# Mixture-of-experts dispatch: the gate table and the first row gather are moved across a stage border, and idle matrix products are added

## The chip, the cores and the metric

The kernel runs as one program on one core of one Trainium2 chip. The metric is the device time of an execution in microseconds; the median of several executions is compared. Times within the kernel come from one profiled execution, counted from the start of its span.

## The reference, cut to what matters

The layer mixes 1024 tokens of width 1024 (a recurrent branch and an attention branch, one output projection), and then runs a mixture of experts: a router picks 4 of 32 experts for each token, and each expert is a clamped SwiGLU with 1024 x 2048 and 1024 x 1024 weights. Only the second part is touched by the change.

```python
logits = (xt @ w_router + b_router).astype(f32)
top_vals, top_idx = lax.top_k(logits, TOP_K)
gates = jax.nn.softmax(top_vals, axis=-1)
...                                     # assignments sorted by expert, padded to blocks
def expert_block(args):
    x_blk, e = args
    gu = x_blk @ w_gate_up[e] + b_gate_up[e]
    g = jnp.minimum(gu[:, :D_EXPERT], SWIGLU_LIMIT)
    u = jnp.clip(gu[:, D_EXPERT:], -SWIGLU_LIMIT, SWIGLU_LIMIT)
    act = (u + 1.0) * (g * jax.nn.sigmoid(SWIGLU_ALPHA * g))
    return act @ w_down[e] + b_down[e]
...
y = ys.reshape(-1, D)[dest].astype(f32) * gate_sorted[:, None]
out = jax.ops.segment_sum(y, token, num_segments=T)
```

## The kernel before, in words

The program has stages A to E (and G, a second form of E that is skipped at run time here). Each stage is a block in which the five engines (TensorE as PE, VectorE as DVE, ScalarE as ACT, GpSimd as POOL, SyncE as SP) run their own instruction streams and meet at its end: every engine drains, and none starts the next stage before all have arrived (these records stand at line L1326, the `with ExitStack()` of stage D).

Stage C ends with the router. Stage D, `stage_d`, is the dispatch. VectorE counts tokens per expert, gives each of the 4096 assignments (32 columns x 128 partitions) a place among up to 49 work items of 256 rows, and splits the place into a low part (128 values) and a high part (98 values). For each batch of 8 columns it writes the one-hot tables `one_hi` and `one_lo` and `val_row = one_hi * row number`; 32 small products `one_lo x val_row` into `p_row` (L1529) then place the token numbers. From them come `m.rows_in` (rows to gather) and `m.rows_out` (rows to add to). After that it does the same with the softmax gates: `ex_hi` and `ex_lo` (two f16 halves), eight multiplications into `val_gate` (L1493, L1494), 32 products into `p_gate` (L1534), and two instructions that make `m.gates` (L1502, L1503). Meanwhile POOL copies the first two columns of `rows_in` and issues two indirect gathers of 128 rows each into `first_rows` (L1402), which is the same memory as `rows` of stage E. SP loads the first three weight slots (2 MB each, L1391). PE runs 28 idle products (L1525) ahead of `p_row`.

Stage E, `stage_e(fast=True)`, runs over work items sorted by class of width (256, 192, 184, ... 96 rows). For each item it computes 8 chunks of gate/up (48 products each) and 4 chunks of down. Every weight chunk is split into a high f16 part by ACT (`split_hi`, L1862) and a low one by VectorE (`split_lo`, L1984). Item 0's rows are transposed on PE (`turn_rows`, L2146: 4 groups of 4), and turned into x_hi by ACT (L1869) and x_lo by DVE (L2004). Head of the stage: each engine loads three numbers into registers (`count` L1686 and two borders, L1651). SP starts slots 3 to 5 (L1701). POOL clears small tiles, `y_t` and `y_rows`, and then gathers the rows of item 1 (L1779, L1783). PE turns the rows, runs 4 idle products (L2177), and then meets `by_class`:

```python
with eng.If(early[-1] > 0):       # L1670: classes 256 and 192; their loops are in here
    ...
lo = early[-1]
for v in range(EARLY, NV):        # one loop body for each width; a body is unrolled
    hi = border(eng, v)           # L1651
    one_class(lo, hi, WIDTHS[v])  # If L1665, Fori L1666
```

No item has width 256 or 192 in this data: item 0 has width 184, so the branch at L1670 is taken, over two unrolled bodies. Stage G is skipped in the same way at L1693.

The body's first instruction on PE is `pe.wait_ge(x_out_s, NP * (i + 1))` (L2205), which wants all x_lo parts; chunk c wants `lo_s` of its split. VectorE's split of chunk 4 stands behind `clip_gate(0)` (L2035), which wants chunk 0's products.

Of the kernel before, what the change touches and what calls it, by code (L numbers as in the profile page):

```python
# [21 lines left out]
P = 128  # L22
# [1293 lines left out]
def stage_d(nc, m, a):  # L1316
# [7 lines left out]
    BATCH = 4  # L1324
    UP = 2.0 ** 15
    with ExitStack() as ctx:  # L1326
        place = [16 * NSLOT * KIB]
        gaps = [(112 * KIB, 124 * KIB), (144 * KIB, 152 * KIB)]

        def at(name, shape, dt):  # L1330
            n = 2 if dt == F16 else 4
            for s_ in shape[1:]:
                n *= s_
            off = place[0]
            for lo, hi in gaps:
                if off < hi and off + n > lo:
                    off = hi
            place[0] = off + -(-n // 64) * 64
            assert place[0] <= 186 * KIB - 8 * KIB or off >= 181 * KIB or place[0] <= 180 * KIB
            return nc.alloc_sbuf_tensor_at("D_" + name, shape, dt, offset=m.base + off)  # L1340

        def sem(name):
# [13 lines left out]
        ex_hi, ex_lo = at("ex_hi", [P, TK], F16), at("ex_lo", [P, TK], F16)  # L1356
        low_part = at("low_part", [P, SLOTB], F32)
        raw, far, ids_f, sums_f = (at(n, [P, SLOTB], F32) for n in ("raw", "far", "ids_f", "sums_f"))
        one_lo = at("one_lo", [P, NG, P, GROUP], F16)
        one_hi = at("one_hi", [P, NG, SLOTB, GROUP], F16)  # L1360
        bd_rows = at("bd_rows", [E_, D], F32)
        val_row = at("val_row", [P, NG, SLOTB, GROUP], F16)
        val_gate = at("val_gate", [P, NG, 2, SLOTB, GROUP], F16)
# [6 lines left out]
        p_gate = ctx.enter_context(nc.psum_tensor("D_p_gate", [P, 2, SLOTB], F32))  # L1370
# [5 lines left out]
        gap_s, ex_s, pos_mm, row_s, row_mm, gate_s, gate_mm = (sem(n) for n in (  # L1376
            "gap_s", "ex_s", "pos_mm", "row_s", "row_mm", "gate_s", "gate_mm"))
        bias_in, bias_mm, bias_s = sem("bias_in"), sem("bias_mm"), sem("bias_s")
        eid_s, eid_mm, items_s = sem("eid_s"), sem("eid_mm"), sem("items_s")
        rows_in_s, zeroed, idx_s = sem("rows_in_s"), sem("zeroed"), sem("idx_s")  # L1380
# [12 lines left out]
        @block.gpsimd  # L1393
        def _(pool):
            token_max = pool.to_reg(S - 1)
            pool.memset(m.first_rows[:], 0.0).then_inc(zeroed, 1)
            pool.wait_ge(zeroed, 1)
            pool.wait_ge(rows_in_s, 1)
            pool.tensor_copy(m.first_idx[:], m.rows_in[:, 0:NB]).then_inc(idx_s, 1)
            pool.wait_ge(idx_s, 1)  # L1400
            for b in range(NB):
                pool.indirect_dma_start(m.first_rows[:, b, :], None, m.h2_d,  # L1402
                                        bass.IndirectOffsetOnAxis(ap=m.first_idx[:, b:b + 1], axis=0),
                                        bounds_check=token_max, oob_is_err=False).then_inc(m.gathered, 16)
# [9 lines left out]
        def _(dve):  # L1414
# [50 lines left out]
            def spread(q, n):  # L1465
                return q[:, GROUP * g:GROUP * (g + BATCH)].rearrange("p (a n) -> p a n", n=GROUP).unsqueeze(2).to_broadcast(
                    [P, BATCH, n, GROUP])

# [3 lines left out]
            for g in range(0, NG, BATCH):  # L1472
# [10 lines left out]
                                          op0=ALU.mult, op1=ALU.mult))  # L1483
            dve.wait_ge(row_mm, 1)
# [3 lines left out]
            dve.tensor_copy(m.rows_in[:], ids_f[:]).then_inc(rows_in_s, 1)  # L1488
            step(dve.tensor_copy(ex_hi[:], ex_q))
            step(dve.tensor_tensor(ex_lo[:], ex_q, ex_hi[:], ALU.subtract))  # L1490
            for g in range(0, NG, BATCH):
                at_g = slice(g, g + BATCH)
                dve.tensor_tensor(val_gate[:, at_g, 0], one_hi[:, at_g], spread(ex_hi[:], SLOTB), ALU.mult)  # L1493
                dve.tensor_tensor(val_gate[:, at_g, 1], one_hi[:, at_g], spread(ex_lo[:], SLOTB), ALU.mult).then_inc(gate_s, 1)  # L1494
            step(dve.tensor_tensor(sums_f[:], ids_f[:], m.spare[:].rearrange("p a b -> p (a b)"), ALU.min))
            step(dve.tensor_copy(m.rows_out[:], sums_f[:]))
            step(dve.tensor_copy(m.bounds[:], upto[0:1, :, E_ - 1]))
            last_wide = WIDTHS.index(HALVES)
            step(dve.scalar_tensor_tensor(out=m.n_wide[:], in0=upto[0:1, NV - 1, E_ - 1:E_], scalar=-1.0,
                                          in1=upto[0:1, last_wide, E_ - 1:E_], op0=ALU.add, op1=ALU.min))  # L1500
            dve.wait_ge(gate_mm, 1)
            step(dve.tensor_scalar(low_part[:], p_gate[:, 1, :], 1.0 / UP, None, ALU.mult))  # L1502
            step(dve.scalar_tensor_tensor(out=m.gates[:], in0=p_gate[:, 0, :], scalar=1.0 / UP, in1=low_part[:],  # L1503
                                          op0=ALU.mult, op1=ALU.add))

        @block.tensor
        def _(pe):
# [18 lines left out]
            for q in range(TK):  # L1526
                g, n = q // GROUP, q % GROUP
                pe.wait_ge(row_s, g // BATCH + 1)
                ins = pe.matmul(p_row[:], one_lo[:, g, :, n], val_row[:, g, :, n], start=q == 0, stop=q == TK - 1)  # L1529
            ins.then_inc(row_mm, 1)  # L1530
            for q in range(TK):
                g, n = q // GROUP, q % GROUP
                pe.wait_ge(gate_s, g // BATCH + 1)
                ins = pe.matmul(p_gate[:], one_lo[:, g, :, n], val_gate[:, g, :, :, n], start=q == 0, stop=q == TK - 1)  # L1534
            ins.then_inc(gate_mm, 1)


NSLOT = 6
FIRST_SLOTS = 3
# [12 lines left out]
def stage_e(nc, m, a, fast):  # L1552
# [21 lines left out]
    with ExitStack() as ctx:  # L1574
# [48 lines left out]
        cleared, gone_s, warm_s = sem("cleared"), sem("gone_s"), sem("warm_s")  # L1623
        peak_s, fold_s, ln2_in, judge_s, bad_s, bad_mm = (sem(n) for n in (
# [14 lines left out]
        def x_bank(g, first):  # L1639
            return p_d[g - 2] if first and g >= 2 else p_t[g % 2]  # L1640
# [135 lines left out]
        def _(pool):  # L1776
# [27 lines left out]
            def run():  # L1804
# [6 lines left out]
                if fast:  # L1811
                    pool.sem_inc(cleared, 1)
                    pool.sem_inc(idx_s, 1)
                    pool.sem_inc(gone_s, 1)
                else:
                    pool.memset(rows[:], 0.0).then_inc(cleared, 1)
                    pool.wait_ge(cleared, 1)
                    gather(0, 1)
# [6 lines left out]
                pool.memset(y_t[:], 0.0).then_inc(yt_s, FREE)  # L1825
                pool.wait_ge(yt_s, FREE)
                pool.memset(y_rows[:], 0.0).then_inc(y_rows_s, FREE)
                pool.wait_ge(y_rows_s, FREE)
                pool.sem_inc(gate_s, FREE)
                pool.sem_inc(up_s, FREE)  # L1830
# [29 lines left out]
        def _(act):  # L1860
# [25 lines left out]
            def run():  # L1886
                if fast:
                    act.wait_ge(w_in[slot(0)], 16)
                    split_hi(0, 0)
                for g in range(NP):  # L1890
                    x_part(0, g, CHUNK, True)
                if fast:
                    for c in range(1, RI):
# [80 lines left out]
        def _(dve):  # L1974
# [31 lines left out]

            n_items = count(dve)
            early = early_borders(dve)

            def run():  # L2010
                if fast:
                    dve.memset(total_all[:], 0.0).then_inc(fold_s, 1)
# [3 lines left out]
                    split_lo(1, 0, 0, True)  # L2016
                    for g in range(NP):
                        x_part(0, g, CHUNK, True)
                    for c in range(1, RI):
# [116 lines left out]
        def _(pe):  # L2136
# [29 lines left out]

            def run():
                turn_rows(0, 0, CHUNK)
                turn_rows(0, 1, CHUNK)
                n_items = count(pe)  # L2170
                early = early_borders(pe)
                turn_rows(0, 2, CHUNK)
                turn_rows(0, 3, CHUNK)
                if fast:

                    for _ in range(4):
                        pe.matmul(p_u[1][:].rearrange("p a n -> p (a n)"), m.ident_b[:],  # L2177
                                  m.ident_b[:].unsqueeze(1).to_broadcast([P, 4, P]), start=True, stop=True)
# [85 lines left out]
def build(nc, a, stages="ABCDEF"):  # L2264
# [60 lines left out]
    m.first_idx = at("first_idx", [P, NB], U32, 202 * KIB + 192)  # L2325
# [46 lines left out]
```

## Time and profile before

| what | value |
|---|---|
| median of 3 executions | 1894.41 us (1893.99 to 1896.55) |
| span of the profiled execution | 1890.9 us |
| stage D, from first to last instruction | 549.9 to 580.7 us |
| stage E, first instruction | 581.6 us |
| first product of item 0 | 591.5 us |
| PE busy over the span | 1792.1 us (95%) |
| DVE, ACT, POOL busy | 75%, 66%, 23% |
| HBM read and written | 466.96 and 47.19 MB |

The execution's own time is its span and what lies around it: the three executions are some 3.5 us longer than the span. "Idle before" is the time in which an engine waited, and "<-" names what released it; sequencer records (PEldq, DVEq, POOLq) are those of the part of an engine that fetches instructions, waits on semaphores and branches, ahead of the engine proper. A landing is counted from the start of the issuing instruction.

### The profile page before, as it was taken

Reading aid. Unit: us, or ns where it says so; the run is one execution under the profiler, and the core shown is the slowest. Engines: PE = TensorE matmul, PEld = TensorE weight load, DVE = VectorE, ACT = ScalarE, POOL = GpSimd, SP = SyncE. Lnnn points to the kernel's source line nnn. Section 1 sums busy time; section 2 is a strip of 40 time slices with the busy share of each in tenths; the row PEclk is TensorE's granted clock in tenths of the full one; section 3 lists DMA queues with packets and bytes.
Section 4 is the critical chain, followed back from the end, with each engine's and each line's share of the span. In section 5 each row is a group of like instructions: output and inputs, shape, how many; then the busy total and the mean of one; then the engine's idle time right before and its main releaser. Section 6 shows DMA issues by size and latency. Waiting matters only on the chain.

```text
span 1890.9 us, 54214 instructions
## 1 busy us (share of the span) xinstructions
PE 1792.1 (95%) x21982; PEld 1645.4 (87%) x21982; DVE 1427.3 (75%) x2714; ACT 1252.4 (66%) x1661; POOL 429.0 (23%) x304
## 2 busy tenths in 40 slices
PE   8999988988987999999999999999999999999996
PEld 7777765667866999999999999998999899999996
DVE  5553647765357888888888889999999977767755
ACT  6565337873114777777777888778887876657654
POOL 4000000001003111111112322323233334434433
PEclk9999999999987999999999999999999999999998
DMA  5211001004539889999999999999999999999993
GB/s 152 56 45 45 23 28 41 1 1 151 175 120 346 287 297 306 307 308 328 321 323 321 335 327 345 324 349 341 352 366 351 359 357 372 373 375 375 367 374 111
DMA packets 251409, 479.08 MB, mean 253 GB/s; under 512 B 17312, under 2 KB 38096, under 8 KB 251264
## 3 DMA queue, kind: packets, MB, share of 16 engines
q1 hardware_dynamic: 231040, 443.59, 64.8%
q0 software_dynamic: 20256, 33.94, 8.2%
q8 instruction: 77, 1.26, 0.3%
q14 instruction: 36, 0.29, 0.0%
HBM read 466.96 MB, written 47.19 MB: 272 GB/s over the span
## 4 chain that ended last, share of the span: by engine, by line
PE 40%; DVE 11%; issue 11%; ACT 6%; DVEq 0%; ACTq 0%; POOLq 0%; POOL 0%
PE E_p_d L2200 6%; DVE E_w_lo L1984 6%; PE E_p_g L2188 4%; PE E_p_g L2190 4%; PE E_p_g L2191 4%; PE E_p_u L2190 4%; PE E_p_u L2188 4%; PE E_p_u L2191 4%; PE E_p_d L2188 3%; PE E_p_d L2191 3%; PE E_p_d L2190 3%; ACT E_w_hi L1862 3%; DVE E_up L2042 2%; PE E_p_t L2146 2%; PE E_p_t L2161 2%
## 5 line engine op out<-in xcount | busy, mean ns | idle before, releaser
L1984 DVE SCALAR_TENSOR_TENSOR E_w_lo<-E_w_st,E_w_hi 128x2048 f16<-128x2048 f32 x348 | 794.8, 2284 | 28.8 <-ACT E_w_hi L1862 27.4
L1862 ACT ACTIVATE E_w_hi<-E_w_st 128x2048 f16<-128x2048 f32 x348 | 661.4, 1906 | 25.4 <-PEq L1326 24.2
L2188 PE MATMUL E_p_g<-E_x_hi,E_w_hi 128*128 128x128 f16 (+9 forms) x2048 | 368.7, 223 | 4.2 <-DVE E_w_lo L1984 4.0
L2190 PE MATMUL E_p_g<-E_x_lo,E_w_hi 128*128 128x128 f16 (+9 forms) x2048 | 368.6, 223 | 1.5 <-issue 1.5
L2188 PE MATMUL E_p_u<-E_x_hi,E_w_hi 128*128 128x128 f16 (+9 forms) x2048 | 366.9, 222 | 2.1 <-DVE E_w_lo L1984 2.1
L2191 PE MATMUL E_p_g<-E_x_hi,E_w_lo 128*128 128x128 f16 (+9 forms) x2048 | 368.6, 223 | 0.0
L2190 PE MATMUL E_p_u<-E_x_lo,E_w_hi 128*128 128x128 f16 (+9 forms) x2048 | 366.8, 222 | 0.0
L2191 PE MATMUL E_p_u<-E_x_hi,E_w_lo 128*128 128x128 f16 (+9 forms) x2048 | 366.8, 222 | 0.0
L2188 PE MATMUL E_p_d<-E_a_hi,E_w_hi 128*128 128x128 f16 (+7 forms) x1408 | 280.1, 230 | 21.8 <-DVE E_a_lo L2059 17.9
L2190 PE MATMUL E_p_d<-E_a_lo,E_w_hi 128*128 128x128 f16 (+7 forms) x1408 | 280.1, 230 | 0.0
L2191 PE MATMUL E_p_d<-E_a_hi,E_w_lo 128*128 128x128 f16 (+7 forms) x1408 | 280.0, 230 | 0.0
L1797 POOL DMA_INDIRECT out<-E_y_rows,E_idx_out x66 | 153.0, 2317 | 485.1 <-ACT E_y_rows L1880 464.1
L2188 PEld LDWEIGHTS E_p_g<-E_x_hi,E_w_hi 128*128 128x128 f16 x2048 | 201.1, 98 | 6.1 <-DVE E_w_lo L1984 4.9
L2188 PEld LDWEIGHTS E_p_u<-E_x_hi,E_w_hi 128*128 128x128 f16 x2048 | 200.4, 98 | 2.8 <-DVE E_w_lo L1984 2.8
L2191 PEld LDWEIGHTS E_p_g<-E_x_hi,E_w_lo 128*128 128x128 f16 x2048 | 201.1, 98 | 1.8 <-issue 1.7
L2190 PEld LDWEIGHTS E_p_g<-E_x_lo,E_w_hi 128*128 128x128 f16 x2048 | 201.1, 98 | 0.7
L2190 PEld LDWEIGHTS E_p_u<-E_x_lo,E_w_hi 128*128 128x128 f16 x2048 | 200.4, 98 | 0.4
L2191 PEld LDWEIGHTS E_p_u<-E_x_hi,E_w_lo 128*128 128x128 f16 x2048 | 200.4, 98 | 0.0
L2188 PEld LDWEIGHTS E_p_d<-E_a_hi,E_w_hi 128*128 128x128 f16 x1408 | 139.0, 99 | 27.7 <-DVE E_a_lo L2059 17.8
L2200 PE MATMUL E_p_d<-E_a_f,E_w_st 128*128 128x112 f32 (+1 forms) x1280 | 150.2, 276 | 6.5 <-DVE E_a_f L2052 6.4
L2200 PEld LDWEIGHTS E_p_d<-E_a_f,E_w_st 128*128 128x128 f32 x1280 | 146.0, 192 | 10.1 <-issue 6.1
L2190 PEld LDWEIGHTS E_p_d<-E_a_lo,E_w_hi 128*128 128x128 f16 x1408 | 139.1, 99 | 0.7
(408 smaller groups left out, 3293.3 us busy)
## 6 DMA issues: line engine op xcount, KB each, us to landing
E_w_st<-in_w_gate_up SPq DMA_DIRECT2D x130, 2048.0 KB, 10.8
E_w_st<-in_w_down SPq DMA_DIRECT2D x64, 2048.0 KB, 10.8
A_w_st<-in_w_in SPq DMA_DIRECT2D x20, 512.0 KB, 3.9
A_x_rows<-in_x SPq DMA_DIRECT2D x8, 512.0 KB, 8.0
C_x_res<-in_x SPq DMA_DIRECT2D x8, 512.0 KB, 4.6
x_rows<-C_x SPq DMA_DIRECT2D x8, 512.0 KB, 5.1
out<-C_x SPq DMA_DIRECT2D x8, 512.0 KB, 5.9
h_rows<-C_h SPq DMA_DIRECT2D x8, 512.0 KB, 4.4
```

The costliest lines, as they stand in the source:

```text
L1797: pool.indirect_dma_start(a.out[0], bass.IndirectOffsetOnAxis(ap=idx_out[:, b:b + 1], axis=0), y_rows[:, b, :], None, bounds_check=token_m ...
L1862: act.activation(w_hi[r][:], staged(c), ACT.Copy, scale=SW).then_inc(hi_s if c < NG else down_hi_s, 1)
L1984: dve.scalar_tensor_tensor(out=w_lo[r][:], in0=staged(c), scalar=SW, in1=w_hi[r][:], op0=ALU.mult, op1=ALU.subtract, accum_out=total[:, c: ...
L2042: ins = dve.tensor_scalar(up[j % 2][:, h, 0:w], p_u[j % 2][:, h, 0:w], bias[:, 8 + 2 * j + h:9 + 2 * j + h], S1 * (LIMIT + 1.0), ALU.add, ...
L2146: ins = pe.transpose(bank[:, q // 2, (q % 2) * P:(q % 2 + 1) * P], rows[:, g // 2, k * P:(k + 1) * P], m.ident[:])
L2161: ins = pe.transpose(p_t[j % 2][:, b, h * P:(h + 1) * P], y_t[:, 2 * j + h, b * P:(b + 1) * P], m.ident[:])
L2188: pe.matmul(o_, wh, hi[:, k, 0:w], start=h == 0 and k == 0, stop=False, skip_group_check=True)
L2190: pe.matmul(o_, wh, lo[:, k, 0:w], start=False, stop=False, skip_group_check=True)
L2191: ins = pe.matmul(o_, wl, hi[:, k, 0:w], start=False, stop=k == KT - 1, skip_group_check=True)
L2200: ins = pe.matmul(banks[:, h, 0:w], staged(c)[:, k, h * P:(h + 1) * P], x[:, k, 0:w], start=h == 0 and k == 0, stop=k == KT - 1, skip_grou ...
```

## The change

Stage D now ends after the token numbers; `ex_hi` and `ex_lo`, `m.bounds` and `m.n_wide` are computed ahead of the wait for `p_row`. The eight `val_gate` multiplications, the 32 `p_gate` products and the two instructions that make `m.gates` move into the head of stage E, and so do the first two gathers (through the ordinary `gather(0, 1)`). The gate tables are shared tiles at addresses that E's `y_t`, `y_rows`, `gate` and `a_f` use later, which puts POOL's clearing of `y_rows` and `y_t` behind `gate_mm`. Four idle products follow each of the first three batches of `p_row`, and 6 + 8 + 8 idle products stand in PE's head of stage E where 4 stood. ACT splits two chunks ahead of the x parts, not one. `p_gate` lies in `p_d[0]`, and the first x parts 2 and 3 use `p_u`.

```diff
@@ stage_d, GpSimd
-            token_max = pool.to_reg(S - 1)
             pool.memset(m.first_rows[:], 0.0).then_inc(zeroed, 1)
             pool.wait_ge(zeroed, 1)
-            pool.wait_ge(rows_in_s, 1)
-            pool.tensor_copy(m.first_idx[:], m.rows_in[:, 0:NB]).then_inc(idx_s, 1)
-            pool.wait_ge(idx_s, 1)
-            for b in range(NB):
-                pool.indirect_dma_start(m.first_rows[:, b, :], None, m.h2_d, ...)
@@ stage_d, VectorE
+            step(dve.tensor_copy(ex_hi[:], ex_q))
+            dve.tensor_tensor(ex_lo[:], ex_q, ex_hi[:], ALU.subtract)
+            dve.tensor_copy(m.bounds[:], upto[0:1, :, E_ - 1])
+            dve.scalar_tensor_tensor(out=m.n_wide[:], ...)
             dve.wait_ge(row_mm, 1)
...
-            for g in range(0, NG, BATCH):
-                dve.tensor_tensor(val_gate[:, at_g, 0], one_hi[:, at_g], spread(ex_hi[:], SLOTB), ALU.mult)
-                dve.tensor_tensor(val_gate[:, at_g, 1], one_hi[:, at_g], spread(ex_lo[:], SLOTB), ALU.mult)
...
-            dve.wait_ge(gate_mm, 1)
-            step(dve.tensor_scalar(low_part[:], p_gate[:, 1, :], 1.0 / UP, None, ALU.mult))
-            step(dve.scalar_tensor_tensor(out=m.gates[:], ...))
@@ stage_d, TensorE
                 ins = pe.matmul(p_row[:], one_lo[:, g, :, n], val_row[:, g, :, n], ...)
+                if n == GROUP - 1 and g % BATCH == BATCH - 1 and g < NG - 1:
+                    for _ in range(4):
+                        pe.matmul(p_warm[:], m.ident_b[:], ...)
-            for q in range(TK):
-                ins = pe.matmul(p_gate[:], one_lo[:, g, :, n], val_gate[:, g, :, :, n], ...)
@@ stage_e, GpSimd
                 if fast:
                     pool.sem_inc(cleared, 1)
-                    pool.sem_inc(idx_s, 1)
-                    pool.sem_inc(gone_s, 1)
+                pool.wait_ge(cleared, 1)
+                gather(0, 1)
                 pool.iota(idx_out[:], ...)
...
-                pool.memset(y_t[:], 0.0).then_inc(yt_s, FREE)
+                pool.sem_inc(gate_s, FREE)
+                pool.sem_inc(up_s, FREE)
+                if fast:
+                    pool.wait_ge(gate_mm, 1)
                 pool.memset(y_rows[:], 0.0).then_inc(y_rows_s, FREE)
+                pool.memset(y_t[:], 0.0).then_inc(cleared, 1)
+                if fast:
+                    pool.wait_ge(gates_made, 1)
+                pool.sem_inc(yt_s, FREE)
@@ stage_e, ScalarE
-                    act.wait_ge(w_in[slot(0)], 16)
-                    split_hi(0, 0)
+                    for c in range(2):
+                        act.wait_ge(w_in[slot(c)], 16)
+                        split_hi(c, c)
@@ stage_e, VectorE
+                    gate_parts(0)
+                    gate_parts(BATCH)
                     ...                       # four small memsets
                     split_lo(1, 0, 0, True)
+                    gate_parts(2 * BATCH)
+                    gate_parts(3 * BATCH)
                     for g in range(NP):
                         x_part(0, g, CHUNK, True)
+                    dve.wait_ge(gate_mm, 1)
+                    dve.tensor_scalar(m.low_part[:], p_gate[:, 1, :], 1.0 / UP_GATE, None, ALU.mult)
+                    dve.scalar_tensor_tensor(out=m.gates[:], ...).then_inc(gates_made, 1)
@@ stage_e, TensorE
-                turn_rows(0, 0, CHUNK)
-                turn_rows(0, 1, CHUNK)
-                n_items = count(pe)
-                early = early_borders(pe)
-                turn_rows(0, 2, CHUNK)
-                turn_rows(0, 3, CHUNK)
                 if fast:
-                    for _ in range(4):
-                        pe.matmul(p_u[1][:]..., m.ident_b[:], ...)
+                    keep_warm(6)
+                    n_items = count(pe)
+                    early = early_borders(pe)
+                    place_gates(0)
+                    place_gates(BATCH)
+                    keep_warm(8)
+                    for g in range(NP):
+                        turn_rows(0, g, CHUNK)
+                    place_gates(2 * BATCH)
+                    place_gates(3 * BATCH)
+                    keep_warm(8)
```

`gate_parts(g)` is the pair of `val_gate` multiplications of one batch; `place_gates(g0)` waits for that batch and runs its 8 products into `p_gate`, and the last one signals `gate_mm`; `keep_warm(n)` is n idle products of 512 columns into `p_g[1]`.

## Rows read from the trace of the kernel before

**Rows 1.** Busy time by stretch: engines, then PEclk, DMA share and GB/s.

```profile
591.00:600.00 9.00, 6.93 (x45) 6.55 (x46) 5.14 (x11) 4.14 (x4) 3.19 (x2) 0.50 1.05 388
600.00:625.00 25.00, 25.00 (x314) 24.98 (x313) 21.54 (x39) 15.32 (x16) 5.02 (x3) 1.00 1.02 370
...
1600.00:1800.00 200.00, 194.82 (x2992) 192.10 (x2990) 147.62 (x295) 127.78 (x165) 84.96 (x42) 1.00 1.05 372
```

**Rows 2.** Chain that ended last, 540 to 680 us: start, length, what.

```profile
589.13 2.22 DVE E_w_lo L1984 x2
...
594.62 1.54 issue
```

**Rows 3.** Sequencer branches of PE at L1670 and L1693: count, ns, start.

```profile
L1670 PEldq COMPARE_BRANCH  x1: 6259/6259/6259, 583.9 to 583.9; - x1
...
L1693 PEldq COMPARE_BRANCH  x1: 3567/3567/3567, 1886.9 to 1886.9; - x1
```

**Rows 4.** Timeline, end of stage D: start, us, engine, line, what.

```profile
572.36 0.26 DVE L1485 COPY D_raw<-D_p_row 128x98 f32<-128x98 f32 x1 [0.44 <-PE D_p_row L1529]
...
573.32 0.17 DVE L1489 CAST D_ex_hi<-D_ex 128x32 f16<-128x32 f32 x1
...
573.75 0.57 DVE L1493 TENSOR_TENSOR D_val_gate<-D_one_hi,D_ex_hi 128x784 f16<-128x784 f16 x1
...
574.34 1.46 POOL L1402 DMA_INDIRECT first_rows<-h_rows,first_idx  x1 [0.57 <-POOL first_idx L1399]
...
574.86 5.12 PE L1534 MATMUL D_p_gate<-D_val_gate,D_one_lo 128*128 128x196 f16 x32 [2.61 <-DVE D_val_gate L1494]
...
577.87 0.21 DVE L1496 CAST rows_out<-D_sums_f 128x98 uint32<-128x98 f32 x1
...
580.39 0.26 DVE L1503 SCALAR_TENSOR_TENSOR gates<-D_p_gate,D_low_part 128x98 f32<-128x98 f32 x1
```

**Rows 5.** Sequencer records of the end of stage D, line L1326.

```profile
L1326 POOLq DRAIN  x1: 6807/6807/6807, 574.6 to 574.6; - x1
...
L1326 DVEq DRAIN  x1: 10/10/10, 580.9 to 580.9; - x1
```

**Rows 6.** Timeline, head of stage E.

```profile
581.66 1.07 PE L2146 MATMUL E_p_t<-ident,E_rows 128*128 128x128 f32 x8 [1.68 <-PEq L1326]
...
583.86 1.97 PE L2146 MATMUL E_p_d<-ident,E_rows 128*128 128x128 f32 x8 [1.13 <-issue]
583.87 0.13 POOL L1819 IOTA E_idx_out<- 128x2 uint32 x1 [6.74 <-issue]
...
585.62 1.91 PE L2177 MATMUL E_p_u<-ident_b 128*128 128x512 bf16 x4
...
589.47 2.79 POOL L1783 DMA_INDIRECT E_rows<-h_rows,E_idx_in  x1 [0.80 <-POOL E_idx_in L1779]
...
600.50 0.73 DVE L2035 TENSOR_SCALAR E_gate<-E_p_g,E_bias 128x184 f32<-128x184 f32 x2 [4.36 <-PE E_p_g L2191]
```

**Rows 7.** Landings of the two gathers of `first_rows` (L1402).

```profile
DMA to landing us min/median/max: 5.2/5.5/5.8
```

**Rows 8.** Landings of stage E's first two gathers (L1783), issued 589.5 and 592.6.

```profile
DMA to landing us min/median/max: 9.6/9.6/9.6
...
DMA to landing us min/median/max: 8.4/8.4/8.4
```

**Rows 9.** Landings of weight slots 3 to 5 (L1701), issued 582.4 to 583.5.

```profile
DMA to landing us min/median/max: 9.4/15.5/21.3
```

**Rows 10.** PE's sequencer at the loop end of item 0 (L1666).

```profile
L1666 PEldq ALU_OP  x1: 32/32/32, 644.4 to 644.4; - x1
```

**Rows 11.** Timeline of PE: the last products of item 0.

```profile
645.51 0.60 PE L2161 MATMUL E_p_t<-ident,E_y_t 128*128 128x128 f32 x4
```

**Rows 12.** Busy time by stretch of 1 us, columns as in rows 1.

```profile
582.00:583.00 1.00, 0.73 (x7) 0.49 (x5) 0.00 (x0) 1.00 (x1) 0.00 (x0) 0.97 0.00 0
583.00:584.00 1.00, 0.14 (x1) 0.15 (x2) 0.12 (x3) 1.00 (x3) 0.13 (x1) 0.50 0.19 45
```

More of the change, by code:

```diff
@@ L1323, in stage_d @@
     NG = TK // GROUP
[L1324 to L1325 removed]
+    UP = UP_GATE
     with ExitStack() as ctx:
         place = [16 * NSLOT * KIB]
[L1328 removed]
+        gaps = [(112 * KIB, 124 * KIB)]
         def at(name, shape, dt):
@@ L1623, in stage_e @@
         cleared, gone_s, warm_s = sem("cleared"), sem("gone_s"), sem("warm_s")
+        val_gate_s, gate_mm, low_part_s, gates_made = (sem(n) for n in ("val_gate_s", "gate_mm", "low_part_s", "gates_made"))
         peak_s, fold_s, ln2_in, judge_s, bad_s, bad_mm = (sem(n) for n in (
@@ L1639, in x_bank @@
         def x_bank(g, first):
-            return p_d[g - 2] if first and g >= 2 else p_t[g % 2]
+            return p_u[g - 2] if first and g >= 2 else p_t[g % 2]
+        SLOTB, N_PAIRS = NB * (ITEMS + 1), T * TOPK // GROUP
+        p_gate = p_d[0][:, :, 0:SLOTB]
         def halves(w):
@@ L1892, in run @@
                 if fast:
-                    for c in range(1, RI):
+                    for c in range(2, RI):
                         act.wait_ge(w_in[slot(c)], 16)
@@ L2165, in _, with keep_warm, place_gates @@
             any_items = None if fast else count(pe)
-            def run():
-                turn_rows(0, 0, CHUNK)
-                turn_rows(0, 1, CHUNK)
-                n_items = count(pe)
-                early = early_borders(pe)
-                turn_rows(0, 2, CHUNK)
-                turn_rows(0, 3, CHUNK)
-                if fast:
-                    for _ in range(4):
-                        pe.matmul(p_u[1][:].rearrange("p a n -> p (a n)"), m.ident_b[:],
-                                  m.ident_b[:].unsqueeze(1).to_broadcast([P, 4, P]), start=True, stop=True)
+            def keep_warm(n):
+                for _ in range(n):
+                    pe.matmul(p_g[1][:].rearrange("p a n -> p (a n)"), m.ident_b[:],
+                              m.ident_b[:].unsqueeze(1).to_broadcast([P, 4, P]), start=True, stop=True)
+            def place_gates(g0):
+                pe.wait_ge(val_gate_s, g0 // BATCH + 1)
+                for q in range(GROUP * g0, GROUP * (g0 + BATCH)):
+                    g, n = q // GROUP, q % GROUP
+                    ins = pe.matmul(p_gate, m.one_lo[:, g, :, n], m.val_gate[:, g, :, :, n], start=q == 0,
+                                    stop=q == GROUP * N_PAIRS - 1, skip_group_check=True)
+                if g0 == N_PAIRS - BATCH:
+                    ins.then_inc(gate_mm, 1)
+            def run():
+                if fast:
+                    keep_warm(6)
[9 more added lines that the diff above has]
+                    keep_warm(8)
+                else:
+                    for g in range(NP):
+                        turn_rows(0, g, CHUNK)
+                    n_items = count(pe)
+                    early = early_borders(pe)
                 def body(i, w):
```

69 lines of the change are left out of this document (32 added, 37 removed).

## The prediction

> **What bounds the kernel now.** I read the busy time by stretch first. From 600 us to the end of stage E PE is the bound: 25.00 of 25 us busy at a granted clock of 1.00, and still 194.8 of 200 us in the narrow items late in the stage, where the DMA engines are full too [rows 1]. The reader is to see that nothing there waits for the head of the stage; a weight load is started when a slot comes free, so it moves with PE's work. What the head wins or loses is therefore carried to the end one for one. The change is worth what it does to one moment: the end of item 0's chunk 0, at 600.3 us, just ahead of the VectorE instruction that waited 4.36 us for it at 600.50 [rows 6].
>
> In the stretch from 591 to 600 PE is at 0.50, the 1.2 GHz level [rows 1]. Chunk 0's 48 products begin at 591.5 and take 8.8 us, 1.54 us of them a hole with no cause on any other engine [rows 2].
>
> Next, the chain of waits names VectorE's splits before chunk 0 [rows 2]. That is only the record nearest in time. The x parts, all that chunk 0 wants beyond its own split, end at 589.1, where that row begins, and PE starts 2.4 us after. The sequencer's records give the true cause: the branch at L1670, over the two unrolled bodies of the unused widths, is reached at 583.9 and takes 6.26 us, to 590.2 [rows 3]. A border load, a compare and a wait follow, 1.36 us, and that is 591.5. So **the head of stage E is bound by how early PE's sequencer reaches this branch**, and by nothing in the idle time of PE itself. The same kind of branch over stage G costs 3.57 us with the DMA engines idle [rows 3].
>
> The Trainium skill has the rule, in "Runtime: NRT & Kernel Launch", section "Instruction fetch mechanics": prefetch runs straight on, and a taken branch to a page that is not held waits for a DMA fetch. The trace agrees with its 6.26 and 3.57 us. By that rule nothing in front of the branch shortens it and the added straight code costs nothing, so it speaks against a change that puts work ahead of it; the sum below has the same numbers from the rows.
>
> **Stage D's end.** The last VectorE instruction ends at 580.65 [rows 4], its drain is over at 580.92, but POOL's drain lasts from 574.6 to 581.41, until the second gather, issued 1.76 us after the first, has landed [rows 5, 4]; PE starts at 581.66 [rows 6]. Both go. In the new order four small instructions (about 0.65 us together, each 0.15 to 0.2) stand between the scaled softmax (ready at 571.9) and the read of `p_row`, so that read moves from 572.36 to about 572.6. `rows_in` and the two instructions to `rows_out` follow: the place of `ex_hi`, 573.32, plus 0.29 and 0.21 and the shift of 0.2 is 574.0 [rows 4]. With 0.5 us for the meeting (0.27 to the drain's end, 0.2 to the first instruction), **stage E begins at 574.5, 7.1 us earlier**.
>
> The 12 idle products among the `p_row` batches: at the low clock four idle ones take some 1.7 us (1.91 with the last one's tail [rows 6]) and 8 products of 98 columns some 0.65 (half of the 0.16 us that a gate product of 196 columns takes [rows 4]); at the high clock half of both, 1.2 together. VectorE makes a batch's three tables in about 1.7 us. So at the high clock they hide in PE's wait for the tables, and at the low one they push the last batch back by up to 2 us. 28 idle products stand right ahead of them and keep PE busy from 557 to 566, so I take 0.
>
> **Stage E's head.** The gathers now wait for the start of the stage. POOL's three register loads took 2.24 us (581.63 to 583.87) [rows 6]; then 0.2 for the copy and 0.8 before the issue, so the first gather is issued at 577.7. Its issue takes 1.46 us, as the first one did in stage D [rows 4], to 2.79 [rows 6], and 0.3 passes, so the second is issued at 579.5 to 580.8. Landing: 5.2 to 5.8 us in stage D [rows 7], where only the tail of the weight loads was in flight, and 8.4 to 9.6 behind three queued loads in stage E [rows 8]. Here slot 2 and slots 3 to 5 are in flight (SP's loads come 7 us earlier as well). Ends: 584.7 and 590.4. I take 579.7 + 6.6 = **586.3**, nearer to stage D's, since less is queued than at 589. Before, the rows were there at 581.4.
>
> VectorE: the eight multiplications cost 3.8 us (573.75 to 577.6, [rows 4]). They run from 576.7, with the first split between them, and are over at about 583.2, under the gather. With rows landed at once they would cost their 3.8. ACT's two splits end at 578.3, under it too. POOL's memsets and `yt_s` come some 5 us after `gate_mm`; they are wanted only at the end of chunk 0 or later, so 0, and the gather of item 1 has until 628.
>
> PE: 6 idle products at 574.5, 16 gate products as VectorE supplies them (0.16 us each at the low clock, 5.12 for 32 [rows 4]), 8 idle products: over by about 583.5, all before 586.3, so none of it costs. Then come, in order, 16 transposes, 16 gate products, 8 idle products, and the branch. The question is how far ahead of the engine the sequencer gets. At item 0's loop end it was at 644.4 while the item's last four transposes ran from 645.7: some 16 products of 0.08 us and these 4 [rows 10, 11]. So it holds about 20 products ahead. Of the 40 now in front of the branch, 20 must have run first: the 16 transposes and 4 gate products. At the low clock that is 3.9 + 0.65 = 4.5 us (8 transposes took 1.97 [rows 6]), at the high one 1.75 + 0.35 = 2.1. PE has been idle for some 3 us before, after which the clock has fallen in this trace (from 0.97 to 0.50 with 1.6 and 1.1 us of idling around eight transposes [rows 6, 12]), so I take 4.1. Before, 12 products were in front and the branch was reached without any wait.
>
> **Sum.** Branch reached 586.3 + 4.1 = 590.4. Branch time between 3.57 and 6.26 [rows 3]; the weights are still in flight until about 595 (604.8 before, [rows 9], less the 7 us of the start and the gap in DMA traffic of some 3 us that closes), so 5.8: 596.2. Plus 1.36: chunk 0 starts at **597.5, 6.0 us later than 591.5**. Chunk 0 itself: at the high clock its 48 products would take 3.8 in place of 7.2, and the 1.54 hole may shrink with idle DMA engines, so from -4.9 to +0.5. But PE has idled again for 2 to 5 us between its idle products and chunk 0, so the clock has mostly fallen; I take -1.2. The next chunks have their splits (VectorE finishes chunk 3's at about 600, before chunk 0 ends). Net **+4.8 us**. That is in the profiled execution (span 1890.9); carried to the median of 1894.41 it is **1899.2 us**. Ends of the sum: 584.7 + 2.1 + 3.57 + 1.36 = 591.7 and -4.9, or -4.7 us; 590.4 + 4.5 + 6.26 + 1.36 = 602.5 and +0.5, or +11.5 us.
>
> **Rivals.**
> 1. Faster, by the clock. The place is chunk 0. If the idle products carry the 2.4 GHz level over the branch, chunk 0 takes some 4 us in place of 8.8, and if the gather lands at 584.7 and the branch costs 3.57 it starts no later than before: -4.7 us, about 1889.7. [...] For it: 22 idle products. Against it: the queue of about 20 forces a hole at least as long as the branch and 1.4 us less 20 products' time. The Trainium skill, "TensorE: Matmul & The Clock Gate", section "HAM oscillation — how this bites in real kernels", has that gaps in PE's work bring the clock down; by it the idle products help up to the branch and not across it. 12%.
> 2. Within 0.2%. The same path with a mean of cheaper terms (landing 585, branch 4.5, half of chunk 0 at the high clock): 585 + 3 + 4.5 + 1.4 = 593.9, +2.4, less 2: about 1895. For it: the DMA engines are emptier when the branch comes. 28%.
> 3. The late gather: it lands like those of stage E, at 589 to 590. Then the branch is reached at 594, chunk 0 starts at 600 or after: +9, 1903.4. For it: the same queue state, three weight loads behind. 10%.
> 4. The forecast, +2.5 to +7: 50%, 8 of these below +3.8.
>
> A difference of 0.2% is 3.8 us, about what a measurement can tell from no change. Faster 12%, within 36%, slower 52%. The range of 8 in 10 is 1892 to 1904.
>
> **What would show it.** Right: stage E's first instructions at 574 to 575; the second gather issued at about 580 and landed at 585 to 588; PE's branch at L1670 reached 3 to 5 us after the landing, taking 3.6 to 6.3 us; chunk 0's first product at 595 to 600; PE's clock at 0.50 for most of chunk 0. Wrong: the branch reached at once after the landing (a deeper queue), a branch under 3 us, or a granted clock of 1.00 from chunk 0's first product on.

## The result and the profile after

The changed kernel took 1901.29 us (median of 6 runs, 1898.62 to 1902.59) against 1894.2 us (6 runs, 1892.21 to 1898.49): ratio 1.0036, 95% interval 1.0023 to 1.0048. It is slower, by 7.1 us of the medians; 4.8 had been forecast.

The two spans, 1900.8 and 1890.9 us, don't compare as they stand: stage D begins at 554.7 in one and at 549.9 in the other, after identical code. Over the twelve profiles of this study that moment lies anywhere from 548.2 to 554.7, and most of the difference arises in stage B, where the mean granted clock of the stretch from 350 to 400 us was between 0.90 and 1.00. (It is 548.2 to 550.1 in the three profiles of the old form, which are the kernel before, e5 and e11, and 549.5 to 554.7 in the nine of the new one; whether that is chance stays open.) So here all times within the head are counted from stage D's start, and the end mark is the loop end of item 0 on PE's sequencer: 644.4 - 549.9 = 94.5 us before [rows 10], 654.7 - 554.7 = 100.0 after, **+5.5 us**.

Behind the head nothing differs. The end of chunk 0 is taken as the start of the first transpose of `turn_y`, which follows its last product. From there to item 0's loop end it is 44.1 us in eleven of the twelve profiles and 44.2 in e9, with PE idle for 0.2 to 0.3 us of them. From the loop end to the end of the span it is 1245 to 1247 us in all. So the whole head is decided by the moment at which chunk 0 ends, and what it wins or loses is carried to the end one for one, as the prediction had it.

First the sequencer's records of the changed kernel (POOL's drain at stage D's end, the branch over the two unused widths, the loop end); columns are line, engine, count, ns, start.

```profile
L1325 POOLq DRAIN  x1: 41/41/41, 556.7 to 556.7; - x1
...
L1657 PEldq COMPARE_BRANCH  x1: 6363/6363/6363, 596.4 to 596.4; - x1
...
L1653 PEldq ALU_OP  x1: 32/32/32, 654.7 to 654.7; - x1
```

POOL's drain, 6.8 us before [rows 5], is gone, and the branch that was reached at 583.9 [rows 3], 34.0 us after stage D's start, is reached at 596.4, 41.7 us after it. Its length is what it was: 6.36 and 6.26 us.

The timeline of the changed kernel, in the same order as [rows 4, 6]:

```profile
578.95 2.72 PE L2176 MATMUL E_p_g<-ident_b 128*128 128x512 bf16 x6 [2.21 <-PEq L1325]
...
583.50 2.87 POOL L1770 DMA_INDIRECT E_rows<-h_rows,E_idx_in  x1 [0.31 <-issue]
...
592.27 1.97 PE L2152 MATMUL E_p_t<-ident,E_rows 128*128 128x128 f32 x8 [6.48 <-DMA E_rows<-h_rows,E_idx_in]
...
596.62 0.69 DVE L1995 SCALAR_TENSOR_TENSOR E_x_lo<-E_p_u,E_x_hi 128x512 f16<-128x512 f32 x1 [0.16 <-ACT E_x_hi L1859]
...
597.26 1.89 PE L2176 MATMUL E_p_g<-ident_b 128*128 128x512 bf16 x8
```

```profile
604.12 0.33 PE L2215 MATMUL E_p_g<-E_x_hi,E_w_hi 128*128 128x184 f16 x1 [4.97 <-issue]
```

```profile
610.77 0.73 DVE L2041 TENSOR_SCALAR E_gate<-E_p_g,E_bias 128x184 f32<-128x184 f32 x2 [5.68 <-PE E_p_g L2218]
```

Between the transposes at 592.27 and the idle products at 597.26 stand the other eight transposes and 16 gate products. The reader is to see the 4.97 us between the last idle product and chunk 0, ended by "issue", which is by nothing that the profile shows on another engine: all x parts were there at 597.3, and VectorE's split of chunk 0 at 585.5. It is the branch, which lasts from 596.4 to 602.8, and the 1.35 us from its end to the first product. The landings of the two gathers, and the clock before, during and after chunk 0 (columns as in [rows 1]):

```profile
DMA to landing us min/median/max: 8.6/8.7/8.7
```

```profile
592.00:604.00 12.00, 6.87 (x40) 5.59 (x40) 9.28 (x14) 5.99 (x6) 5.34 (x4) 0.78 0.83 301
604.00:610.00 6.00, 5.88 (x41) 5.84 (x42) 1.09 (x5) 3.29 (x3) 2.79 (x2) 0.53 0.94 354
```

### The profile page after: what moved, and what is told of

It reads as the page before. It is cut to its first block, busy times and chain, and to the rows that moved or that the text cites. A ratio compares the mean times of both kernels' runs of the same rounds, so it can differ in the third digit from the quotient of the medians.

```text
span 1900.8 us, 54269 instructions
## 1 busy us (share of the span) xinstructions
PE 1801.0 (95%) x22012; PEld 1649.4 (87%) x22012; DVE 1427.5 (75%) x2714; ACT 1252.2 (66%) x1661; POOL 428.6 (23%) x304
## 4 chain that ended last, share of the span: by engine, by line
PE 39%; issue 12%; DVE 11%; ACT 6%; DMA 0%; DVEq 0%; POOLq 0%; ACTq 0%; POOL 0%
PE E_p_d L2227 6%; DVE E_w_lo L1975 5%; PE E_p_g L2215 4%; PE E_p_g L2217 4%; PE E_p_g L2218 4%; PE E_p_u L2218 4%; PE E_p_u L2217 4%; PE E_p_u L2215 3%; PE E_p_d L2215 3%; PE E_p_d L2218 3%; PE E_p_d L2217 3%; ACT E_w_hi L1852 3%; DVE E_up L2048 2%; PE E_p_t L2152 2%; PE E_p_t L2167 1%
```

## The experiments

Each was timed beside the kernel before, and a ratio is that of the run to the kernel before, with its 95% interval. The median of the kernel before was 1892.54 us beside e1 to e4, 1894.54 beside e5, e11, e6 and e9, and 1894.22 beside e8 and e12. The microseconds expected for e1 to e4 were worked out from 1894.2, so they are 1.7 us high on the scale on which these four were measured. "Head" is the time from stage D's start to item 0's loop end (94.5 us in the kernel before, 100.0 in the changed one).

| run | base | head, us | ratio | interval |
|---|---|---|---|---|
| changed kernel | | 100.0 | 1.0036 | 1.0023 to 1.0048 |
| e1: branch under the gather | changed | 90.6 | 0.9989 | 0.9976 to 1.0001 |
| e2: short queue | changed | 95.3 | 1.0006 | 0.9992 to 1.0020 |
| e3: no idle products in E | changed | 98.3 | 1.0019 | 1.0006 to 1.0032 |
| e4: weights after the rows | changed | 95.8 | 1.0024 | 1.0012 to 1.0035 |
| e5: branch first | before | 94.7 | 0.9994 | 0.9979 to 1.0008 |
| e11: no far branch | before | 89.4 | 0.9968 | 0.9955 to 0.9981 |
| e6: e1 and e4 | changed | 89.8 | 0.9963 | 0.9949 to 0.9976 |
| e9: e6, PE's work rearranged | changed | 89.7 | 0.9952 | 0.9934 to 0.9969 |
| e8: no idle products in D | changed | 100.9 | 1.0045 | 1.0027 to 1.0063 |
| e12: e1 without the last 8 idle products | changed | 95.2 | 1.0008 | 0.9996 to 1.0020 |

One microsecond of the head should be 0.0005 of the ratio. In nine of the eleven rows the difference of the head from 94.5 us lies within the interval. In two it does not: by its head e4 would be at 1.0007 and e9 at 0.9975. A head is read from one profile, and what the rest of the difference is in these two is not shown.

**e1, the branch put under the gather.**

```diff
                     keep_warm(6)
                     n_items = count(pe)
                     early = early_borders(pe)
-                    place_gates(0) ... keep_warm(8)       # 32 + 16 + 16 products
+                    def head():
+                        place_gates(0) ... keep_warm(8)   # the same
...
             with eng.If(early[-1] > 0):
+                head()
                 ...
+            with eng.If(early[-1] < 1):
+                head()
+                eng.nop()
```

> The changed kernel, with PE's branch over the two unused widths taken right after the three register loads, and the gate products, transposes and idle products written behind it (in both arms). Theory (the branch, reached late because 40 products stand in front of it and only about 20 are held, sets chunk 0): the 6.3 us of the branch pass under the gather; chunk 0 starts when the last idle product is done, 6.9 us after the rows land in place of 11.9, so 5 us faster than the changed kernel, and up to 3 more if the clock of 1.00 now reaches into chunk 0: 1893.5 to 1896.5. Rival A (chunk 0 waits for the x parts and the landing alone): they end 5 us after the landing whatever the branch does; then also about -5 to -7, but the after kernel would have had no gap, so its own gap of 5 us contradicts it. Rival B (the loss is the gather's landing and the branch record is only the sequencer waiting for PE): no change, 1901.

Measured: 1890.52 us where the kernel before had 1892.54. The head is 9.4 us shorter than the changed kernel's. The sequencer's record of the branch, and chunk 0's first product and the transposes of `turn_y` that follow its last (timeline of PE):

```profile
L1657 PEldq COMPARE_BRANCH  x1: 6347/6347/6347, 580.7 to 580.7; - x1
```

```profile
596.79 0.24 PE L2224 MATMUL E_p_g<-E_x_hi,E_w_hi 128*128 128x184 f16 x1
...
600.59 0.60 PE L2173 MATMUL E_p_t<-ident,E_y_t 128*128 128x128 f32 x4
```

The branch is as long as ever, now from 580.7 to 587.0, and the rows land at 591.8. Chunk 0 starts right behind the idle products and takes 3.8 us in place of 6.4: PE has no gap before it and its granted clock stays at 1.00. What sets chunk 0 now is PE's own work. From the landing to chunk 0 it runs 16 transposes, 16 gate products and 8 idle products without a gap, 5.0 us, while the x parts are there 1.1 us before. That is less than the 6.9 us expected, since the clock is at 1.00 in the transposes too (0.50 in the changed kernel), and so the head came out 9.4 us shorter where 5 to 8 had been expected. VectorE's splits of chunks 1 to 3 last until 603, but PE does not wait for them. Rival B is out: the record is not a wait for PE.

**e2, the queue ahead of the branch made short.**

```diff
                     place_gates(0); place_gates(BATCH)
                     keep_warm(8)
+                    place_gates(2 * BATCH); place_gates(3 * BATCH)
+                    keep_warm(8)
                     for g in range(NP):
                         turn_rows(0, g, CHUNK)
-                    place_gates(2 * BATCH); place_gates(3 * BATCH)
-                    keep_warm(8)
```

> The changed kernel with all 32 gate products and 16 idle products in front of the transposes: between the landing of the rows and the branch stand 16 transposes alone, which the sequencer can hold. Theory: the branch is reached within 0.3 us of the landing in place of 4.1 us, still takes 6 us, chunk 0 starts 4 us earlier: 1897.3 (1896 to 1899). If the branch time, not its reach, follows PE's products: chunk 0 earlier only by the products taken out of the way, 24 x 0.2 = 3.5 us or nothing. Clock rival: with no idle products after the transposes chunk 0 is as slow as before or slower; it was at 0.50 anyway, so 0.

Measured: 1894.37 against 1892.54 us, head 4.7 us shorter than the changed kernel's. The rows were there at 590.4, and the branch starts at once:

```profile
L1657 PEldq COMPARE_BRANCH  x1: 6205/6205/6205, 590.5 to 590.5; - x1
```

So the 4.1 us between landing and branch were the queue, as the theory had it.

**e3, no idle products in stage E.**

```diff
-                    keep_warm(6)
...
-                    keep_warm(8)
...
-                    keep_warm(8)
```

> The changed kernel without the 22 idle products in the head of stage E (those of stage D stay). Theory: 16 transposes and 16 gate products stand between landing and branch; with about 20 held the branch is reached once 12 transposes have run, 2.9 us after the landing in place of 4.1, so 1.2 us faster: 1900. Clock theory (idle products pay): chunk 0 or the transposes lose time at 0.50 and the kernel is 1 to 3 us slower: 1902 to 1904.

Measured: 1897.27 against 1892.54 us, head 1.7 us shorter. The landing was at 590.3, the branch is reached 3.0 us later; 2.9 had been worked out from a queue of 20.

```profile
L1657 PEldq COMPARE_BRANCH  x1: 6257/6257/6257, 593.3 to 593.3; - x1
```

The idle products of the changed kernel thus cost time in the head and bought none: chunk 0 starts after a gap of 5.0 us with them and of 5.3 without. The intervals of the two ratios overlap, so it is the profile and not the timing that tells them apart.

**e4, weight slots 3 to 5 held back until the rows are there.**

```diff
                 e0 = expert(sp, 0)
+                sp.wait_ge(gathered, 16 * NB)
                 for q in range(FIRST_SLOTS, NSLOT):
                     load(e0, q)
```

> The changed kernel, with SP's loads of weight slots 3 to 5 held back until the first gather has landed. Theory (8.7 us landing is the queue of weight loads): only the tail of slots 0 to 2 is in flight, landing 5.2 to 6 us after the issue, so rows 2.7 to 3.5 us earlier, and all behind them too: 1898 (1896.5 to 1899). The branch then runs into the weight loads as before, 6 us. Rival (the landing is slow for another reason, as the descriptors' writing on POOL): landing stays at 8.7, 1901. If late slots hurt: a wait of ACT for slot 3 at chunk 2 of item 0, slower.

Measured: 1896.0 against 1892.54 us, head 4.2 us shorter. The landings:

```profile
DMA to landing us min/median/max: 4.5/5.4/6.2
```

The second gather lands after 6.2 us in place of 8.7: the queue of weight loads cost 2.5. The other 1.7 us of the head are the branch, reached 3.9 us after the landing in place of 4.1, and chunk 0, which took 5.1 us in place of 6.4. The held loads delay nobody in item 0: from chunk 0's end on it takes the same 44.1 us. The branch still took 6.29 us. The ratio, 1.0024, shows less than the head: its interval overlaps that of the changed kernel.

**e5, the same edit as e1 on the kernel before.**

```diff
-                turn_rows(0, 0, CHUNK); turn_rows(0, 1, CHUNK)
                 n_items = count(pe)
                 early = early_borders(pe)
-                turn_rows(0, 2, CHUNK); turn_rows(0, 3, CHUNK)
-                ... 4 idle products
+                def head():
+                    for g in range(NP):
+                        turn_rows(0, g, CHUNK)
+                    ... 4 idle products
```

> The kernel before with the same edit as e1: PE takes the branch over the two unused widths right after its register loads, and the 16 transposes and 4 idle products stand behind it. Theory (the branch costs 6.3 us of PE's sequencer wherever it stands, and only what runs beside it decides): here the rows have landed when stage E begins, so nothing hides it. The branch is over 8.4 us into the stage (590.0 on the scale of the profile before), transposes and x parts follow (5 us), chunk 0 starts at about 595 to 596 in place of 591.5: 3.5 to 4.5 us slower than before, 1896.5. Rival (the branch is slow because it waits for the products queued ahead of it): with nothing queued it takes well under 1 us and the kernel is 2 to 6 us faster than before.

Measured: 1892.54 against 1894.54, ratio 0.9994, head +0.2 us: no difference, where +4 had been expected. The rival is out as well, since with no product ahead of it the branch is as long as ever:

```profile
L1670 PEldq COMPARE_BRANCH  x1: 6537/6537/6537, 582.2 to 582.2; - x1
```

```profile
594.95 0.25 PE L2200 MATMUL E_p_g<-E_x_hi,E_w_hi 128*128 128x184 f16 x1 [1.21 <-DVE E_x_lo L2010]
...
598.75 0.60 PE L2167 MATMUL E_p_t<-ident,E_y_t 128*128 128x128 f32 x4
```

Chunk 0 did start late, 15.0 us into stage E in place of 9.9. But it took 3.8 us in place of 8.8: the clock was at 1.00, after a gap of 1.2 us in place of 4.0, and the hole inside it had gone. The start of chunk 0 alone is not the price; its clock and the hole weigh as much.

**e11, the kernel before without the branch.** The code of the widths 256 and 192 is left out.

```diff
-            with eng.If(early[-1] > 0):
-                lo = 0
-                for v in range(EARLY):
-                    one_class(lo, early[v], WIDTHS[v])
-                    lo = early[v]
-                eng.nop()
```

> The kernel before without the code of the two widths (256 and 192) that no item of this data has, so that no branch over them is needed. It leaves out what other data would need; the work done here is the same. Theory: chunk 0 waits for the x parts (589.1 on the scale before) in place of the branch, so it starts 2 to 2.4 us earlier; the hole of 1.54 us in chunk 0, a fetch behind the branch, may go too: 2 to 4 us faster, 1889.5. Rival (the x parts or the split set chunk 0, as the chain of waits says): no change.

Measured: 1887.91 against 1894.54 us, ratio 0.9968: 6.1 us faster by the ratio (6.6 by the medians), 2 more than the 2 to 4 expected.

```profile
589.82 0.33 PE L2182 MATMUL E_p_g<-E_x_hi,E_w_hi 128*128 128x184 f16 x1 [1.76 <-DVE E_x_lo L1998]
...
595.37 0.60 PE L2155 MATMUL E_p_t<-ident,E_y_t 128*128 128x128 f32 x4
```

Chunk 0 now waits for the x parts. It starts 7.7 us into stage E in place of 9.9, and takes 5.6 us, without a hole and at the high clock from its middle on. With the branch went the code of two widths, so the code behind it lies elsewhere, and whether the hole went with the branch or with the place of the code is not told apart. Branch and hole together cost the kernel before some 5 to 6 us.

**e6, e1 and e4 together.**

> The changed kernel with both: the branch of PE under the gather (as e1), and weight slots 3 to 5 loaded only once the first gather has landed (as e4). Theory: the rows land 6.2 us after the second gather's issue in place of 8.7, the branch is over before that, and chunk 0 starts 6.9 us after the landing or less: 2.5 us faster than e1, so 1888.0. Second question, the price of the branch when fewer weight loads are in flight: it starts 2.3 us into stage E, while the tail of slots 0 to 2 is landing; if load makes the 6.3 us, it is now between 3.5 and 6.3. Rival: the held loads come late for ACT's split of slot 3 and give the gain back.

Measured: 1887.54 against 1894.54 us, ratio 0.9963, the head 0.8 us shorter than e1's. The second gather landed after 6.0 us, at 588.0, 2.8 sooner than in e1. But PE was busy with gate and idle products, at a clock of 0.50, until it began the transposes at 590.2, so about 2 us of that were lost. The branch was shorter this once:

```profile
L1657 PEldq COMPARE_BRANCH  x1: 4687/4687/4687, 579.7 to 579.7; - x1
...
L1686 PEldq COMPARE_BRANCH  x1: 4712/4712/4712, 1884.8 to 1884.8; - x1
```

The second record is the branch over stage G in the same kernel. With the DMA engines at 0.06 it took 4.71 us, longer than in any other profile. So the shorter first branch is not shown to come from fewer loads in flight.

**e9, the same with PE's work rearranged.** Ahead of the branch 6 idle products, 16 gate products and 14 idle ones; behind it 16 transposes and 16 gate products.

> As e6, and with what PE does arranged around the landing: 16 gate products and 14 idle ones stand ahead of the branch (the sequencer holds them, so they run while it branches), and behind it the 16 transposes, 16 gate products and no idle product. Theory: the branch is reached 4.2 us into stage E and over at 10.5, just as the rows land (10.8); chunk 0 starts when the x parts are done, 4.5 to 5 us after the landing in place of e6's 6.9, with no gap in PE's work before it, so at a clock of 1.00: 1.5 to 2 us faster than e6, 1886.5, and the fastest of all. Clock rival: without idle products between transposes and chunk 0 its products run at 0.50 (3 us slower than e6).

Measured: 1885.79 us against 1894.54, ratio 0.9952. The interval overlaps e6's and the heads are 89.7 and 89.8, so e9 is not told from e6. The branch was reached 4.7 us into stage E and took 6.33 us again. It ended at 588.0, some 0.3 us after the rows were there, and the first transpose follows at once. Chunk 0 starts 6.0 us after that and takes 4.1 us, at a clock of 1.00 without any idle product between the transposes and it; the clock rival is out. PE again works without a gap up to chunk 0: its 16 transposes and 16 gate products take these 6.0 us, since the clock was at 0.50 after 3.0 us of idling. The x parts were there at 593.2, 1.0 us before chunk 0. e6 begins its transposes later after the landing, but runs them, the gate products and 8 idle ones at a clock of 1.00 in 4.9 us, and so the two come to nearly the same head. **Both beat the kernel before and the changed one.**

**e8, no idle products in stage D.**

> The changed kernel without the 12 idle products among the row products of stage D. Theory (they cost nothing at the high clock and buy nothing, since VectorE is read out of p_row 0.4 us after PE is done anyway): within 1 us of the changed kernel, stage D's length within 0.3 us of its 24.2. Rival (they carry the clock into stage E): stage E's first products at 0.50, but they run under the gather, so no time either; a change of more than 2 us would show that I miss something.

Measured: ratio 1.0045, interval 1.0027 to 1.0063, with the changed kernel's 1.0036 inside. Stage D took 24.2 us from its start to PE's first product of stage E, as with them. There they cost nothing and bought nothing that can be seen. But the head is 0.9 us longer than the changed kernel's, and chunk 0 took 7.3 us in place of 6.4, with a hole behind its first product that the changed kernel does not have:

```profile
602.56 0.31 PE L2217 MATMUL E_p_g<-E_x_lo,E_w_hi 128*128 128x184 f16 x1 [1.51 <-issue]
```

The program differs only in the 12 products left out, far ahead of this place.

**e12, e1 without the 8 idle products ahead of chunk 0.**

> e1 (the branch under the gather) without the 8 idle products behind the last gate products. They stand between the x parts' end and chunk 0: in e1 chunk 0 began 1.1 us after the x parts. Theory: chunk 0 starts about 1 us earlier, at a clock of 1.00 as in e1, since the gap left in PE's work is under 1 us; but VectorE's splits of chunks 1 to 3 end no earlier, so 0 to 1 us: 1889.5 to 1890.5 where e1 has 1890.5. Clock rival (idle products pay): chunk 0 falls to 0.50 and the kernel is 2 to 4 us slower than e1.

Measured: 1894.32 against 1894.22 us, ratio 1.0008, and the head 4.6 us longer than e1's. The direction is the clock rival's, its cause is not:

```profile
582.42 0.34 PE L2189 MATMUL E_p_d<-val_gate,one_lo 128*128 128x196 f16 x1 [6.51 <-DVE val_gate L2007]
588.06 2.63 PE L2189 MATMUL E_p_d<-val_gate,one_lo 128*128 128x196 f16 x15 [5.30 <-issue]
```

Chunk 0 took 3.8 us, at the high clock, here too (0.24 us per record, as in e1). What is new is a hole of 5.3 us after one gate product, in straight code just behind the branch. Branch and hole together take PE until 588.1, the gate and idle products that follow until 592.7, and the transposes start 5.6 us after the rows are there, at 587.1. The edit touches nothing ahead of the hole: it takes out eight products that come later, and moves where the code lies.

## Why the prediction was right

By its own steps, counted from stage D's start where the step is a moment:

- **What bounds the head.** Right, and shown: the chain of waits named VectorE, the sequencer's branch did it. e2 takes 24 products out of the queue ahead of the branch and gets 4.7 us of the head back, e1 moves the branch itself under the gather and gets 9.4, and e11 takes it away and the kernel before becomes 6.1 us faster. That the head's loss is carried to the end is shown by the 44.1 us and the 1245 to 1247 us behind chunk 0.
- **Stage D's end.** Predicted 24.6 us into it (574.5 - 549.9), measured 24.2.
- **The gather.** The second issue was forecast 5.2 us into stage E and came at 4.55. The landing is the term that was mis-sized: 6.6 us taken, 8.7 measured. I had put it nearer to stage D's 5.2 to 5.8 [rows 7] because less would be queued than at 589; in fact it behaved like stage E's [rows 8], and e4 shows that slots 3 to 5 make the difference.
- **VectorE's and ACT's moved work.** At nothing, as forecast: VectorE's last multiplication ends at 587.4, 4.9 us before the rows. POOL's clearing comes at 597.5 and stops nobody.
- **Reach of the branch.** 4.1 us after the landing, measured 4.1 (592.3 to 596.4). e3 gave 3.0 with 32 products ahead and e2 0.1 with 16, so a queue of this kind holds at three points. Its size was read a little too large. The transposes of [rows 11] start at 645.51 and not at 645.7, and the trace has 17 products, these four among them, that had not started at 644.4. When the branch is reached, 23 of the 40 products have started in the changed kernel, e4 and e8, and 15 of the 32 in e3: again 17 are left. So 23 products had to start and not 20, at the low clock nearly throughout; that the time came out the same is in part luck.
- **The branch.** 5.8 taken, 6.36 measured. I had counted on emptier DMA engines. They were emptier, at a share of 0.36 and 0.14 in the two stretches from 601 to 603 us, and the branch was no shorter.
- **Chunk 0.** Its start was forecast 23.0 us into stage E and came at 25.2. It took 6.4 us (604.1 to 610.6) where 8.8 less 1.2 had been taken: the hole did not appear, and the clock rose in its last microsecond. These 1.2 us less meet 2.2 us more at the start, of which 1.5 are the landing (2.1 less the 0.65 of the earlier issue) and 0.6 the branch. That the sum came out within a microsecond rests in part on these two misses of opposite sign. No row told whether the hole would come: e8, the same kernel but for 12 products in stage D, has it.
- **Sum.** +4.8 forecast, +5.5 in the trace. The medians differ by 7.1; the 1.6 us between are not explained by the head, and lie within what the stages before D vary by. An execution also takes some time around its span: 1.7 to 1.8 us in the changed kernel, 2.2 to 3.3 in the later executions of the kernel before. If that held here, the spans would differ by some 0.7 us more than the medians. This part is argued, not shown.

The faster rival failed where it was said to: the idle products did not carry the clock over the branch. PE's last one ended at 599.1, and the granted clock was 0.89 from 602 to 603 us and 0.50 from there to chunk 0. Rival 3, the late gather, came half true: its landing of 8.4 to 9.6 us happened, but counted from stage D's start the rows were there at 37.6 us, which is 587.5 on its scale and not 589 to 590. Its 9 us did not come, since the issue was earlier and chunk 0 quicker.

On the fetch in straight code, the Trainium skill ("Runtime: NRT & Kernel Launch", "Instruction fetch mechanics") has that crossing from one block of instructions to the next is mostly hidden. The holes behind the branch, 1.54 us in the kernel before [rows 2], 1.51 us in e8 and 5.3 us in e12, are not hidden. If they are such crossings, that statement does not hold just behind a branch; no run here shows that they are.

## What to carry to other kernels

When the chain of waits ends in "issue" or in a releaser that was done long before, read the sequencer's own records: a taken branch over two unrolled bodies cost 6.3 us here, and it belongs at the start of a wait that exists anyway, not behind the work that follows the wait. Moving a transfer across a stage border takes it out of the drain, but the transfer then meets whatever the new stage queues first; let the small one that everybody waits for go ahead of the large ones. Idle products did not keep the clock over the 5.0 us gap of the branch here, and in front of the branch they lengthened the queue that delays it (1.1 us between the changed kernel and e3). And measure what an idle product or a moved line does to the whole head: a change of twelve products far away made a hole of 1.5 us in e8.

## What the runs showed of the hardware that was not expected

- PE's sequencer goes 17 products ahead of the engine: 17 had not started when it reached the branch in the changed kernel, e3, e4 and e8, and when it reached item 0's loop end in the kernel before. From landing to branch it took 4.1, 3.0 and 0.1 us with 40, 32 and 16 products in between.
- The branch over the two unrolled bodies took 6.21 to 6.54 us in ten of the eleven kernels that have it, and 4.69 once (e6). The branch over stage G took 3.45 to 4.01 us in eleven of the twelve and 4.71 once, in the same e6, with the DMA engines nearly idle (shares of 0.04 in the kernel before and 0.06 in e6). Load alone doesn't sort them: in e9 the first branch took 6.33 us with the DMA engines at 0.59 and 0.28 over its two halves, less than the 0.78 of e6's. What sets its length stays open.
- A second hole can follow in straight code, and it comes and goes with edits that take out or move products elsewhere: 1.54 us in the kernel before, 1.51 us in e8, 5.3 us in e12, none in the changed kernel and the other experiments. What makes it is not shown.
- Two gathers of 128 rows landed after 5.2 and 5.8 us while a weight load's tail was in flight [rows 7], after 8.6 and 8.7 us with three more loads issued beside them, and after 4.5 and 6.2 us with these held back (e4).
